# A two-layer hybrid decoder step: the second early attention item earlier among the projections, and the decode items' cache places shifted along

## The diff under test

The third `diff_dec` item becomes the second item behind the projections, and three pairs of neighbours in the order of the later items change places accordingly. It takes the place of the two early ones in `cache`; the fourth, and every second pair behind it, change places between `cache` and the ring, and the waits ahead of the transfers follow. The first early item's values come behind half block 4 (before: 5). The second early item's scores, transposes and values come behind half blocks 8, 10 and 11 (before: 12, 14 and 15), and its steps on ScalarE and VectorE move to match.

```diff
-MIXER = EARLY + [("win_pro", 0), ("win_pro", 1), ("diff_dec", 2), ("win_pro", 2), ("diff_pro", 0), ("diff_dec", 3),
+MIXER = EARLY + [("win_pro", 0), ("diff_dec", 2), ("win_pro", 1), ("win_pro", 2), ("diff_dec", 3), ("diff_pro", 0),
                  ("win_pro", 3), ("win_dec", 0), ("diff_pro", 1), ("win_dec", 1), ("diff_pro", 2), ("win_dec", 2),
                  ("diff_pro", 3), ("win_dec", 3)]
-PLACES = [[("diff_dec", 0), ("diff_dec", 1), ("diff_dec", 3), ("win_dec", 1), ("win_dec", 3), ("cross_dec", 0),
+PLACES = [[("diff_dec", 0), ("diff_dec", 1), ("diff_dec", 2), ("win_dec", 0), ("win_dec", 2), ("cross_dec", 0),
            ("cross_dec", 2)],
-          [("diff_dec", 2), ("win_dec", 0), ("win_dec", 2), ("cross_dec", 1), ("cross_dec", 3)]]
+          [("diff_dec", 3), ("win_dec", 1), ("win_dec", 3), ("cross_dec", 1), ("cross_dec", 3)]]
...
 # SyncE: diff_pair(g)
-                        elif g == 2:
+                        elif g == 3:
                             sp.wait_ge(w_used.sem, w_used.upto(l, POS_MIX + H_OUT // 2 - (0 if b2 else 2)))
                         elif b2 == 0:
-                            sp.wait_ge(o_psum.sem, o_psum.upto(l, after("diff_dec", 0 if g == 1 else 1)))
+                            sp.wait_ge(o_psum.sem, o_psum.upto(l, after("diff_dec", g - 1)))
 # SyncE: cross_pair(0)
-                            sp.wait_ge(o_psum.sem, o_psum.upto(l, after("win_dec", 3)))
+                            sp.wait_ge(o_psum.sem, o_psum.upto(l, after("win_dec", 2)))
 # GpSimd: the output projection's weights into the ring
-                        pool.wait_ge(o_psum.sem, o_psum.upto(l, after("win_dec", 2)))
+                        pool.wait_ge(o_psum.sem, o_psum.upto(l, after("win_dec", 3)))
 # TensorE: behind half block t of the token-major projections
                         elif t == 2:
                             transposes(0, 0)
-                        elif t == 5:
+                        elif t == 4:
                             pe.wait_ge(tm_dve.sem, tm_dve.upto(l, 3))
                             values(0, 0)
-                        elif t == 12:
+                        elif t == 8:
                             scores(1, 0)
-                        elif t == 14:
+                        elif t == 10:
                             transposes(1, 0)
-                        elif t == 15:
+                        elif t == 11:
                             values(1, 0)
 # ScalarE
-                    elif j == 14:
+                    elif j == 10:
                         exponentials(1)
-                copies(1)
+                    elif j == 12:
+                        copies(1)
 # VectorE
                     token_major(n, 2)
+                    if n == 2:
+                        outputs(1)
+                    low_half(H_TM + 4 * n + 6)
+                    if n == 0:
+                        outputs(0)
+                    elif n == 1:
+                        maxima(1)
+                    low_half(H_TM + 4 * n + 7)
                     if n < 2:
-                        low_half(H_TM + 4 * n + 6)
-                        if n == 0:
-                            outputs(0)
-                        low_half(H_TM + 4 * n + 7)
                         low_half(H_TM + 4 * n + 8)
-                low_half(H_TM + 14)
-                maxima(1)
-                low_half(H_TM + 15)
-                normalise(1)
+                    if n == 1:
+                        normalise(1)
                 half_done(dve, l, H_TM + 15)
                 decode_rows(3).then_inc(tm_sum.sem, 1)
-                outputs(1)
                 attention(NE, len(MIXER))
```

## What the kernel has to compute

```python
x = ffn_sublayer(x, ffn1_in[l], ffn1_out[l], ...)
aq, ak, av, ag, bq, bk, bv, cq, ck, cv = project_mixers(x, w_in[l])
o_a, st = retention(aq, ak, av, state_ret[:, l], pos, T)
o_b = dilated_sample(bq, bk, bv, cache_win_k[:, l], cache_win_v[:, l], rel_bias[:, :H_B])
past_k = cache_diff_k[page_table, l].reshape(Bd, past_len, H_C, 2, DQK_C)
past_v = cache_diff_v[page_table, l].reshape(Bd, past_len, H_C, DV_C)
k_all, v_all = jnp.concatenate([past_k, ck], 1), jnp.concatenate([past_v, cv], 1)
o_c = diff_attend(cq, k_all, v_all, pos, kpos, rel_bias[:, H_B:], lam)
x = mixer_merge(x, o_a, ag, o_b, o_c, lam_init, diff_subln_g[l], w_out[l], ...)
x = cross_sublayer(x, cache_mem_k[:, l], cache_mem_v[:, l], w_xq[l], w_xo[l], ...)
x = ffn_sublayer(x, ffn2_in[l], ffn2_out[l], ...)

def diff_attend(q, k, v, qpos, kpos, bias_c, lam):
    s = jnp.einsum('bqhmd,bkhmd->bhmqk', q, k) * DQK_C ** -0.5 + bias   # causal mask left out here
    p = jax.nn.softmax(s, axis=-1)
    return jnp.einsum('bhqk,bkhe->bqhe', p[:, :, 0] - lam * p[:, :, 1], v)
```

## Where the time went without the edit

| what | value |
|---|---|
| time, median of 3 executions | 1868.51 us (1856.34, 1868.51, 1871.36) |
| the profiled execution: its own time, its span | 1865.09 us, 1863.4 us |
| busy TensorE matmul, VectorE, ScalarE | 1740.6 us (93%), 926.1 us (50%), 670.4 us (36%) |
| mean granted clock of TensorE | 0.965 |
| share of the chain that ended last: TensorE, VectorE, DMA, ScalarE | 84%, 7%, 4%, 3% |

### One profiled run, no edit

How to read it: one execution, slowest core, us unless ns; L and a number is a source line. 1 busy time by engine, 2 the same in 40 slices (tenths; PEclk the granted TensorE clock), 3 DMA queues, 4 the chain that set the end, 5 groups by cost and what they waited for, 6 DMA issues and landing times.

```text
span 1863.4 us, 29839 instructions
## 1 busy us (share of the span) xinstructions
PE 1740.6 (93%) x12302; PEld 1588.5 (85%) x12302; DVE 926.1 (50%) x1497; ACT 670.4 (36%) x931; POOL 114.3 (6%) x220
## 2 busy tenths in 40 slices
PE   7999999977899799999999999998688998999997
PEld 6999998745789599999999999986468886999997
DVE  5545354454564464553455544544546534645534
ACT  3432243333253343333243432433422532433322
POOL 0000100000000000001100001000000000000010
PEclk9999999978899999999999999999888999999998
DMA  7443463687245734443434434656653565344342
GB/s 244 148 146 131 142 226 137 213 315 294 83 137 190 267 140 139 155 139 130 166 109 157 152 117 158 226 205 225 281 207 110 180 218 216 113 138 156 128 142 75
DMA packets 62898, 319.40 MB, mean 171 GB/s; under 512 B 8922, under 2 KB 11354, under 8 KB 37706
## 3 DMA queue, kind: packets, MB, share of 16 engines
q0 software_dynamic: 31104, 205.53, 31.8%
q1 hardware_dynamic: 31690, 112.36, 16.0%
HBM read 307.08 MB, written 10.79 MB: 171 GB/s over the span
## 4 chain that ended last, share of the span: by engine, by line
PE 84%; DVE 7%; DMA 4%; ACT 3%; issue 1%; SPq 0%; DVEq 0%; ACTq 0%
PE ps L620 21%; PE ps L621 21%; PE ps L622 21%; PE ps L587 4%; PE ps L736 2%; PE ps L737 2%; PE ps L738 2%; DMA cache<-in_wkv 2%; PE ps L941 1%; DMA ring<-in_ckv 1%; DVE bn L1478 1%; PE ps L853 1%; PE ps L734 1%; PE ps L733 1%; DMA cache<-in_ckv 1%
## 5 line engine op out<-in xcount | busy, mean ns | idle before, releaser
L620 PE MATMUL ps<-x_high,w_high 128*128 128x320 f32 x1408 | 437.9, 311 | 0.5 <-DVE w_low L1423 0.5
L621 PE MATMUL ps<-x_low,w_high 128*128 128x320 f32 x1408 | 436.7, 310 | 0.0
L622 PE MATMUL ps<-x_high,w_low 128*128 128x320 f32 x1408 | 436.6, 310 | 0.0
L1127 ACT ACTIVATE w_high<-ring 128x2048 fp32r<-128x2048 f32 (+1 forms) x152 | 256.8, 1691 | 471.1 <-PE ps L622 470.1
L1423 DVE TENSOR_TENSOR w_low<-ring,w_high 128x2048 fp32r<-128x2048 f32 (+1 forms) x152 | 305.6, 2011 | 140.0 <-ACT w_high L1127 139.6
L620 PEld LDWEIGHTS ps<-x_high,w_high 128*128 128x128 f32 x1408 | 265.8, 189 | 2.3 <-DVE w_low L1423 1.5
L621 PEld LDWEIGHTS ps<-x_low,w_high 128*128 128x128 f32 x1408 | 265.9, 189 | 0.0
L622 PEld LDWEIGHTS ps<-x_high,w_low 128*128 128x128 f32 x1408 | 265.7, 189 | 0.0
L620 PE MATMUL ps<-h_high,w_high 128*128 128x320 f32 x704 | 219.9, 312 | 0.0
L556 POOL DMA_DIRECT2D ring<-in_w x216 | 114.1, 529 | 1712.5 <-PE ps L622 1250.2
L622 PE MATMUL ps<-h_high,w_low 128*128 128x320 f32 x704 | 217.5, 309 | 0.0
(11 more groups left out here) (297 smaller groups left out, 2433.8 us busy)
## 6 DMA issues: line engine op xcount, KB each, us to landing
ring<-in_w POOLq DMA_DIRECT2D x152, 1024.0 KB, 5.1
ring<-in_w POOLq DMA_DIRECT2D x64, 704.0 KB, 4.3
cache<-in_dkv SPq DMA_DIRECT2D x96, 256.0 KB, 5.5
cache<-in_ckv SPq DMA_DIRECT2D x8, 2048.0 KB, 11.4
ring<-in_ckv SPq DMA_DIRECT2D x8, 2048.0 KB, 7.7
ring<-in_wkv SPq DMA_DIRECT2D x8, 1536.0 KB, 10.4
cache<-in_wkv SPq DMA_DIRECT2D x8, 1536.0 KB, 7.8
ring<-in_dkv SPq DMA_DIRECT2D x32, 256.0 KB, 4.0
```

The lines of the kernel that those rows point to most:

```text
L620: mm(out, wh, xh, start=first, stop=False)
L621: mm(out, wh, xl, start=False, stop=False)
L622: return mm(out, wl, xh, start=False, stop=last)
L1127: fn(w_high[:, pos % 2, 0:n], ring[:, pos % RING, 0:n], ACT.Copy).then_inc(hi_w.sem, 1)
```

## Forecast, written ahead of the run

The prediction took TensorE as the bound, in the attention items in turns with VectorE, ScalarE and cache transfers. Shorter waits win 3 us a layer, the moved work about cancels: 6 us off 1868.5 gives 1862 us, range 1851 to 1872.

## Timing with the edit

Slower: a run takes 0.96% more time than it did.

| kernel | time, median | range | ratio to before, 95% interval |
|---|---|---|---|
| before (17 executions) | 1862.3 us | 1854.7 to 1871.4 | |
| with the change (17) | 1879.7 us | 1869.1 to 1889.8 | 1.0096 (1.0078 to 1.0115) |

What follows compares the result with a forecast made beforehand.

Steps and rivals of the forecast that it cites:

- the two about cancel: Projections and attention start: 2.4 us lost by moving the second early item's values, offset by the third item's 3.64 us scores.
- The way to a slower kernel that the prediction named: First item's values wait for VectorE, third item's pages land late, clock falls: 4 us a layer, 1872 us; over 1% slower: 0.03.
- 3 us a layer from the waits in the attention: Attention items: shorter waits for VectorE and window caches win 1.5 us sure and 2 us likely per layer, taken as 3 us.
- The moved values: Second early item's values move from the projections' end into the stretch TensorE bounds: 2.4 us lost.
- The third item's scores: Start of the attention: scores of 3.64 us at lowered clock fit into idle time, if their pages have landed.
- The window pairs: Attention: second pair's 2.71 us cache wait goes, about 1 us returns at the third, the fourth's 1.23 us stays.
- About 1 us comes back: Third window pair in the attention: about 1 us of what is won returns as a wait for its cache.
- The wait of 3.53 us for VectorE: Before the first prompt differential item's transposes, behind VectorE's rotations: perhaps half of the 3.53 us goes.

## Review

### Why the prediction was wrong

**The main cause.** In each layer TensorE waits inside the projections for the second early item's pages, 4.50 and 5.82 us, and computes that item's scores at half clock behind it (3.64 us in place of 1.92 us). With that item's pages cut to a quarter of their bytes, and nothing else altered, the time fell from 1879.7 to 1867.6 us: about 12 of the 17.4 us are this wait and the slow clock behind it. The first and the second early item share one place; the second's pages can be asked for only behind the first's values, and land 19 us later (20.4 us in the second layer), while the change leaves 14.7 us up to the scores (25.6 us before).

**The step that failed first: "the two about cancel".** The prediction set the second early item's values, 2.4 us moved into the stretch that TensorE bounds, against the third item's scores, which fill idle time at the start of the attention. It asked whether the third item's pages would have landed by then, and never asked it of the second item's, though its scores move by four half blocks and its pages move by one. The trace of before could tell. There the issues for that item begin as the first item's values end, and from there the DMA engines are busy almost without a gap, at 376 GB/s, to about 342 us (SyncE's issues; then, from another view, the busy share of the DMA engines in 40 slices of 326.2 to 350 us):

```profile
326.44 8.93 SPq L475 DMA_DIRECT2D cache<-in_dkv  x16
```

```profile
DMA  4899999999699999999999989899200100000026
```

These 15.7 us are already longer than the four half blocks (14.7 us). The way to a slower kernel that the prediction named, 4 us a layer, looked at the first item's values (they wait 0.83 us for VectorE) and at the third item's pages (they were in time), not at this.

**The second step that failed: 3 us a layer from the waits in the attention.** With the second item's pages cut, so without the wait in the projections, the kernel still took 5.8 us more than before, where 6 us less had been forecast. By the prediction's sum the attention items should have become some 10.8 us shorter in two layers: 6 us of waits, and 4.8 us through the third item's scores, to pay for the values. They took 161.7 us before and 158.3 us with the change (159.9 us with the cut pages), and 4.7 us of the 161.7 were the values, which have left them. With the early items' steps moved but the order and places of before they took 159.2 us, so the new order itself changed them by under 1 us. Single waits went as the prediction had it, but others came in their place, as the next paragraphs tell.

**The moved values: right.** 2.4 us a layer were forecast. Without a wait for the second item's pages, with that item's steps two half blocks later than in the change, the projections take 70.65 us in place of 67.33 us: 3.3 us a layer. Of these 0.83 us is the wait for VectorE's copies ahead of the first item's values, which the prediction named only in its way to a slower kernel; the other 2.5 us are the values. (At the end of the projections, where the values came from, the trace of before shows TensorE waiting for VectorE, 1.10 and 1.25 us, and not for ScalarE as the prediction has it.)

**The third item's scores: right, and little won.** They were to fit into the idle time at the start of the attention, and ran there at full clock, 1.92 us in place of 3.64 us. But TensorE then stands 3.48 us for VectorE ahead of the transposes of the first prompt item: they start 6.3 us behind the end of the projections, with the change as before it.

**The window pairs: the mechanism was right, the size not.** The wait for the second pair's cache was to go, and about 1 us of it to come back ahead of the third. It went in both layers, and the pair's transfer was issued 6.3 us sooner, counted from the end of the projections ("about 6 us" was forecast). "About 1 us comes back" was too small: the waits for window pairs sum to 9.1 us in two layers before (first layer 2.71 and 1.23, second 2.40 and 2.75) and to 8.9 us after (1.52 and 2.61, 2.71 and 2.08). The wait moved from the second pair to the third and fourth; nothing was gained where 1.7 us a layer had been expected.

**The wait of 3.53 us for VectorE** at the first prompt differential item fell to 0.75 us in the first layer and 1.62 us in the second, more than the half that was forecast. Against it stand the 3.48 us at the start of the attention, where 2.35 us of waits for VectorE lay before, and a wait for ScalarE ahead of the fourth `diff_dec` item's transposes of 2.40 and 2.34 us, where 1.22 and 1.36 us lay before.

**What the place allows.** With the new order and places alone and the steps left where they were, the third item's scores wait 13.1 us in each layer (1886.5 us). With the steps two half blocks later than in the change, the second item's wait is gone and the third's is 6.3 and 7.1 us (1872.0 us). One place takes three items through a chain in series: values, 19 us of transfer, scores to values, some 14 us of transfer, scores. Sliding the steps moves the wait from one end to the other, and none of these runs was faster than the kernel before. No positions other than these were tried, and the ring's traffic was not varied: the second item's pages ran beside 2.10 MB of weights, while in the run with the steps two half blocks later the third item's pages, in the first layer, ran beside none and landed in 14.6 us. Whether the second's would have come in time without those weights is open.

### What to carry to other kernels

Before a step is moved ahead, look at what its operands wait for: the transfer into a shared buffer starts when the last reader is done, not when the program has it, and the time from there to the landing must fit between the old reader and the new one. Slack that a trace does not show as a wait (25.6 us for a transfer that took 17 to 20 us in these runs) is used up silently, so write it down for each transfer next to the step that is moved. And a wait in a stretch that one engine bounds cost all of itself here, and the clock behind it as well: 10.3 us of waits made the projections 14.4 us longer than with the item's pages cut to a quarter. Beside other engines' work a wait cost less: with the steps two half blocks later, 13.4 us of waits at the start of the attention made the attention items 6.1 us longer than in the run with the pages cut (166.0 against 159.9 us).

### What the runs showed of the hardware

A short gap can cost more than itself: with the change, behind the idle 4.50 us ahead of the second early item's scores, the granted clock was 0.50 from 346.04 to 350.00, and the sixteen score matmuls took 3.64 us; behind a gap of 2.48 us, in the run with the early items' steps moved but the order and places of before, they took 3.37 us. At full clock they take 1.92 us. The Trainium skill, "TensorE: Matmul & The Clock Gate", section "What's actually happening", describes a gate with two levels, 1.2 and 2.4 GHz, and the lower one as the state after idleness; 0.50 and the near doubling agree. Yet the length of a gap alone does not tell whether the clock falls. A gap of 2.71 us was followed, in the kernel before, ahead of the second window pair's scores in the first layer, by scores of 2.79 us; with the change, ahead of the third pair's in the second layer, by scores of 1.50 us, no slower than those without a wait:

```profile
1362.94 1.50 PE L862 MATMUL ps<-cache,qw 128*32 128x512 f32 x16 [2.71 <-DMA cache<-in_wkv]
```
